# The last mixer taken tile by tile: output product inside the attention, tile 0 chosen first, tile 1's expert queries between the expert sums

### Which function is being tuned?

```python
def diff_attn_core(q, k, v, lam):
    s = jnp.einsum('bqhid,bkhid->bhiqk', q, k).astype(jnp.float32) * (HEAD_DIM ** -0.5)
    pr = jax.nn.softmax(s, axis=-1)
    a = pr[:, :, 0] - lam * pr[:, :, 1]
    return jnp.einsum('bhqk,bkhe->bqhe', a.astype(v.dtype), v)

def mixer_output(o, p, attn_g, lam_init, pool_w, pool_scale, conv_w, conv_out_w, w_out):
    attn = attn_out_norm(o, attn_g, lam_init)        # rms norm per head
    pool = pool_branch(...)
    conv = conv_branch(...)
    g = jax.nn.sigmoid(p[..., GATE_OFF:]).reshape(b, l, N_BRANCH, D_MODEL)
    merged = g[:, :, 0] * attn + g[:, :, 1] * pool + g[:, :, 2] * conv
    return merged @ w_out

def peer_ffn(x, w_q, sub_keys, u_emb, v_emb):        # 256 tokens x 8 heads x 16 experts
    q = (xc @ w_q).reshape(PEER_CHUNK, PEER_HEADS, 2, PEER_HALF)
    s = jnp.einsum('thid,hikd->thik', q, sub_keys)
    s1, i1 = lax.top_k(s[:, :, 0], PEER_TOPK)
    s2, i2 = lax.top_k(s[:, :, 1], PEER_TOPK)
    ...
    top_s, pos = lax.top_k(cand, PEER_TOPK)
    eidx = jnp.take_along_axis(cidx, pos, axis=-1)
    gate = jax.nn.softmax(top_s, axis=-1)
    u = u_emb[eidx]
    hid = jax.nn.gelu(jnp.einsum('td,thkd->thk', xc, u))
    return jnp.einsum('thk,thkd->td', gate * hid, v_emb[eidx])

# the last of the two layers: keys and values of the context, then the stream x alone
pkv = cn @ wl[:, K_OFF:POOL_OFF]                     # cn: normed context
o = blocked_diff_attn(q, concat([k, kc]), concat([v, vc]), lam)
h = h + mod[:, 2] * mixer_output(o, p, ...)
xn2 = modulate(rms_norm(h, norm2_g[l]), mod[:, 3], mod[:, 4])
h = h + mod[:, 5] * peer_ffn(xn2, peer_wq[l], peer_keys[l], peer_u[l], peer_v[l])
```

### What does the change do?

- Last attention: ACT also squares each head's output and sums it (`accum_out`) as it copies it, in place of DVE's multiply and reduce over a whole tile; the mean is taken and the gate applied for tile 0 at units 11 and 12, before at 11 and 14.
- `w_out` of the last mixer no longer goes through the weight buffers: it is loaded whole into the ring of the expert rows once the rows of the stage before are used. The output product of tile 0 is put inside the attention, at step 16 of 19.
- After the attention: tile 0's sum and norm, then queries, sub-keys and choice of tile 0; the output product of tile 1 follows the first group of tile 0's queries, its norm follows the first choice. Tile 1's four groups of queries come between the first expert sums, eight sums ahead of each.
- The second half of the query weights is loaded into work memory of its own after the last attention product, so that both tiles can use it.
- The context's norm is done tile by tile, tile 0 before the last expert rows of the stage before are added, and its keys (`k3`) are computed tile by tile.

```diff
-O_STATS_AT, O_ROOT_AT, O_APPLY_AT = 11, 13, 14
+O_MEAN_AT, O_APPLY_AT, WO_AT = 11, 12, 16
 VALUES_AFTER = 3
...
         out.append(((f"pk{r}", 0), "peer_keys", l, 0, 128, None))
-        quarters(f"wo{r}", "w_out", l, 0)
+        if r != 2:
+            quarters(f"wo{r}", "w_out", l, 0)
...
     def peer(r, l):
-        halves(f"pq{r}", "peer_wq", l, 0, 2 * D)
+        halves(f"pq{r}", "peer_wq", l, 0, D if r == 2 else 2 * D)
...
         OT = wk(0, KD, S)
+        OT_2 = [acc[:, :].rearrange("p (k s) -> p k s", k=KD), wk(0, KD, P)]
+        QUERY_LATE = [[wk(1024, 2, 512), wk(2048, 2, 512)], [wk(3072, 2, 512), wk(4096, 2, 512)],
+                      [wk(12288, 2, 512), wk(13312, 2, 512)], [wk(5120, 2, 512), acc[:, :].rearrange("p (k c) -> p k c", k=2)]]
...
         out_stored = sem("out_stored")
+        wo_landed, late_landed = sem("last_out_weights_landed"), sem("late_query_weights_landed")
...
-            def attention(s, units, scores, turns, values, between=None):
+            def attention(s, units, scores, turns, values, between=None, first=None):
...
                 for u in range(len(units) + late):
+                    if first:
+                        first(u)
                     if u < len(units):
...
+                def context_ready(t):
+
+                    input_turned(3, t)
+                    for g in range(2):
+                        pe.wait_ge(*at("read", "xnT", ("m", 3), t, g))
+
...
                         tile_by_tile(f"q{r}", xnT, ("q", r), input_ready)
+                    elif n == "k" and r == 3:
+                        tile_by_tile("k3", CNT, ("k", 3), context_ready)
                     else:
...
                     rows_of(f"g0{r}", xnT, ("g0", r))
-                    turn_norm(("m", 3))
-                    wait_norm(("m", 3))
                     qkv(3, "kv")
...
-                attention(r, M_UNITS[r], scores, turns, values, modulate if r == 0 else None)
                 def merged_turned(t):
...
+                def keys_turned():
+                    i, w = weights(f"pk{r}", 0, 16, 128)
+                    for g in range(GROUPS):
+                        b = rot(("keysT", r, g))
+                        for j in range(4):
+                            ins = pe.transpose(PS[:, b, j * P:(j + 1) * P], w[:, 4 * g + j, :], ident)
+                        done(ins, "keysT", r, g)
+                    release(i)
+
                 if r == 2:
-                    merged_turned(0)
-                else:
-                    rows_of(f"g0{r}", xnT, ("g0", r))
-                    branches(r)
-                i, w = weights(f"pk{r}", 0, 16, 128)
-                for g in range(GROUPS):
-                    b = rot(("keysT", r, g))
-                    for j in range(4):
-                        ins = pe.transpose(PS[:, b, j * P:(j + 1) * P], w[:, 4 * g + j, :], ident)
-                    done(ins, "keysT", r, g)
-                release(i)
-                if r != 2:
-                    for t in range(T):
-                        merged_turned(t)
+                    attention(r, M_UNITS[r], scores, turns, values, None, lambda u: out_tile(0) if u == WO_AT else None)
+                    state["banks"] = list(range(2, 8))
+                    keys_turned()
+                    return
+
+                attention(r, M_UNITS[r], scores, turns, values, modulate if r == 0 else None)
+                rows_of(f"g0{r}", xnT, ("g0", r))
+                branches(r)
+                keys_turned()
+                for t in range(T):
+                    merged_turned(t)
                 out_w = []
                 for t in range(T):
-                    if r == 2 and t:
-                        merged_turned(t)
                     for g in range(2):
...
+            def out_tile(t):
+
+                pe.wait_ge(*at("merged", 2, t))
+                turn(MERGEDS[2][:, t, :], ("oT", 2, t), KD)
+                for g in range(2):
+                    pe.wait_ge(*at("read", "oT", 2, t, g))
+                pe.wait_ge(wo_landed, 64)
+                banks = [rot(("wo", 2, t, n)) for n in range(2)]
+                for kk in range(KD):
+                    for n, b in enumerate(banks):
+                        ins = pe.matmul(PS[:, b, :], OT_2[t][:, kk, :], ring[:, kk, 512 * n:512 * n + 512], start=(kk == 0), stop=(kk == KD - 1))
+                        if kk == KD - 1:
+                            done(ins, "wo", 2, t, n)
+                    if kk < KD - 1:
+                        done(ins, "wo_row", t, kk)
+                same("pe", "product", "wo_row", t, KD - 1)
+
             def peer_front(r):
-                if r:
+                if r == 1:
                     state["banks"] = state["banks"][2:]
...
+
+                if r == 2:
+                    def late(g):
+                        pe.wait_ge(late_landed, 16 * 2 * len(QUERY_LATE))
+                        return [], lambda kk, a, b: QUERY_LATE[2 * (g - 2) + kk // 4][kk % 4 // 2][:, kk % 2, a:b]
+
+                    of = []
+                    for g in range(GROUPS):
+                        of.append(halves("pq2", 2 * g) if g < 2 else late(g))
+                        if g == 0:
+                            turned(0)
+                            normed(0)
+                        queries(0, g, of[g][1])
+                        subkeys(0, g)
+                        if g == 0:
+                            out_tile(1)
+                    turned(1)
+                    normed(1)
+                    state["banks"] = [2, 3, 4, 5]
+                    for g in range(GROUPS):
+                        sum_rows(HEAD_PAIR // GROUPS)
+                        queries(1, g, of[g][1])
+                        release(*of[g][0])
+                        subkeys(1, g)
+                    return
...
             peer_front(2)
-            for t in range(T):
-                sum_rows(len(SUMS[2, t]))
+            sum_rows(len(SUMS[2, 0]) - HEAD_PAIR)
+            sum_rows(len(SUMS[2, 1]))
             assert state["w"] == len(W) and state["summed"] == len(PE_ITEMS)
...
+
+            def load_last_out():
+
+                first = ITEMS.index((2, "u", 0, 0))
+                for m in range(first - NG, first):
+                    sp.wait_ge(*used_wait(m))
+                for q in range(4):
+                    v = DR["w_out_2"][1].rearrange("(k p) n -> p k n", p=P)[:, 2 * q:2 * q + 2, :]
+                    sp.dma_start(ring[:, 2 * q:2 * q + 2, :], v).then_inc(wo_landed, 16)
+
+            def load_late_queries():
+
+                sp.wait_ge(*at("product", "O", 2, len(M_UNITS[2]) - 1))
+                v = DR["peer_wq_2"][1].rearrange("(k p) n -> p k n", p=P)
+                for i, parts in enumerate(QUERY_LATE):
+                    c, k = 512 * (2 + i // 2), KD // 2 * (i % 2)
+                    for j, dst in enumerate(parts):
+                        sp.dma_start(dst, v[:, k + 2 * j:k + 2 * j + 2, c:c + 512]).then_inc(late_landed, 16)
...
                 ("k3", 0): [(load_rows, "ag_2")],
-                ("pk2", 0): [(load_rows, "m2_2")],
-                ("wo2", 0): [(load_rows, "n2_2", "sc2_2", "sh2_2")],
+                ("pk2", 0): [(load_last_out,), (load_rows, "m2_2", "n2_2", "sc2_2", "sh2_2")],
             }
...
                 sp.dma_start(slot[:, 0:k * c].rearrange("p (k c) -> p k c", k=k), v).then_inc(w_landed[i % NW], 16)
+            load_late_queries()
             sp.wait_ge(*at("h_peer", 2, T - 1))
...
                     pool.wait_ge(*used_wait(m - NG))
+                if (r, kind, t) == (2, "u", 0) and k < NG:
+                    pool.wait_ge(*at("product", "wo_row", T - 1, m % NG))
                 if kind == "gate":
...
                     for t in range(T):
+                        if (n, r, t) == ("k", 3, 1):
+                            put_turned(("xnT", ("m", 3), 1), KD, CNT, 1)
                         for m in range(2):
...
                     branches(r)
-                    norm(("m", 3), H["c"], [("h_peer", 0, T - 1), ("g2_merged", r)])
+                    tile_norm(("m", 3), H["c"], 0, ("g2_merged", r))
                     for t in range(T):
...
                               "read", "g0", r, t, n)
-                    norm_turn(("m", 3))
+                    put_turned(("xnT", ("m", 3), 0), KD, CNT, 0)
+                    tile_norm(("m", 3), H["c"], 1, ("h_peer", 0, T - 1))
                     heads_in(3, "kv", l)
...
                         act.wait_ge(*at("product", "O", r, n))
+                        if r == 2:
+                            A(act.activation(E[:, 128 * (n % 8):128 * (n % 8) + 128], bank("O", r, n)[:, 0:P], ACT.Square,
+                                             scale=head_scale[:, n % 4, 0:1], accum_out=gss[:, qt, h:h + 1]))
                         A(act.activation(OS[r][:, qt, h * P:(h + 1) * P], bank("O", r, n)[:, 0:P], ACT.Copy,
                                          scale=head_scale[:, n % 4, 0:1]), "read", "O", r, n)
```

(101 more changed lines are left out.)

### What did one profiled run look like?

How to read it: one execution, slowest core, us unless ns; L and a number is a source line. 1 busy time by engine, 2 the same in 40 slices (tenths; PEclk the granted TensorE clock), 3 DMA queues, 4 the chain that set the end, 5 groups by cost and what they waited for, 6 DMA issues and landing times.

```text
span 3559.8 us, 31303 instructions
## 1 busy us (share of the span) xinstructions
PE 2836.4 (80%) x10826; PEld 1533.4 (43%) x10826; DVE 2232.1 (63%) x4437; ACT 604.7 (17%) x1456; POOL 1614.1 (45%) x1556
## 2 busy tenths in 40 slices
PE   5999998878877999947677766899998957767766
PEld 3557587546333575732222222347545822222222
DVE  1421179997678666796666664587646776666644
ACT  1320011223113101111111111110015111111111
POOL 0000024325537554456666666545400266666665
PEclk8999999887999999969999999999999989999999
DMA  7654479988889889989999999799951699999998
GB/s 262 207 209 152 171 248 338 315 301 321 333 310 323 319 329 350 351 318 373 370 369 369 377 360 371 294 338 369 383 198 36 226 361 369 372 365 377 368 370 330
DMA packets 347192, 1112.98 MB, mean 313 GB/s; under 512 B 37155, under 2 KB 48611, under 8 KB 346140
## 3 DMA queue, kind: packets, MB, share of 16 engines
q0 software_dynamic: 223024, 811.71, 61.1%
q1 hardware_dynamic: 124012, 299.27, 23.4%
HBM read 1106.57 MB, written 4.29 MB: 312 GB/s over the span
## 4 chain that ended last, share of the span: by engine, by line
PE 43%; DVE 17%; POOL 15%; DMA 12%; issue 9%; ACT 2%; another core or an unknown queue 1%; SPq 0%; POOLq 0%; DVEq 0%; ACTq 0%
PE PS L599 19%; POOL ring L1256 15%; PE PS L558 14%; DMA ring<-in_peer_v,eidx 6%; DVE ring L1699 5%; DMA ring<-in_peer_u,eidx 4%; PE PS L683 3%; PE PS L995 2%; PE PS L621 2%; DVE acc L1705 1%; PE PS L704 1%; ACT work L1271 1%; DVE work L1790 1%; DVE work L1784 1%
## 5 line engine op out<-in xcount | busy, mean ns | idle before, releaser
L683 PE MATMUL PS<-ring,diag 128*128 128x512 f32 x1984 | 990.8, 624 | 499.8 <-DMA ring<-in_peer_v,eidx 330.3
L1256 POOL DMA_INDIRECT ring<-in_peer_u,eidx x768 | 808.7, 1053 | 1169.6 <-DVE work L2280 566.2
L1256 POOL DMA_INDIRECT ring<-in_peer_v,eidx x768 | 795.4, 1036 | 615.3 <-DVE acc L1705 201.8
L1699 DVE SCALAR_TENSOR_TENSOR ring<-ring,PS 128x1024 f32<-128x1024 f32 x512 | 620.9, 1217 | 436.4 <-DMA ring<-in_peer_u,eidx 399.6
L683 PEld LDWEIGHTS PS<-ring,diag 128*128 128x128 f32 x1984 | 345.5, 193 | 1132.6 <-issue 928.1
L599 PE MATMUL PS<-wring,xnT 128*128 128x512 f32 x1344 | 583.5, 596 | 2.8 <-ACT work L1271 1.6
L558 PE MATMUL PS<-xnT,wring 128*128 128x128 f32 (+1 forms) x2896 | 484.6, 329 | 23.5 <-issue 20.0
L558 PEld LDWEIGHTS PS<-xnT,wring 128*128 128x128 f32 x2896 | 442.9, 195 | 63.0 <-issue 23.2
L599 PEld LDWEIGHTS PS<-wring,xnT 128*128 128x128 f32 x1344 | 256.6, 191 | 323.1 <-issue 318.7
L1299 ACT ACTIVATE diag<-const,small 128x128 f32<-128x128 f32 x496 | 188.7, 398 | 987.8 <-PE PS L683 488.1
L1271 ACT ACTIVATE work<-PS 128x512 f32<-128x512 f32 (+4 forms) x333 | 180.8, 578 | 940.3 <-PE PS L599 386.2
(11 more groups left out here) (214 smaller groups left out, 2077.8 us busy)
## 6 DMA issues: line engine op xcount, KB each, us to landing
wring<-in_w_in SPq DMA_DIRECT2D x128, 1024.0 KB
wring<-in_w_mod SPq DMA_DIRECT2D x48, 1024.0 KB
wring<-in_peer_wq SPq DMA_DIRECT2D x24, 1024.0 KB
wring<-in_ab_w_in SPq DMA_DIRECT2D x13, 1024.0 KB
wring<-in_conv_out_w SPq DMA_DIRECT2D x12, 1024.0 KB
wring<-in_w_out SPq DMA_DIRECT2D x12, 1024.0 KB
ring<-in_peer_u,eidx POOLq DMA_INDIRECT x768
ring<-in_peer_v,eidx POOLq DMA_INDIRECT x768
```

The source lines that it names most:

```text
L683: ins = pe.matmul(PS[:, b + c, :], diag[:, state["summed"] % ND, :], ring[:, m % NG, 512 * c:512 * c + 512], start=(k == SUMS[r, t][0]), s ...
L1256: pool.indirect_dma_start(ring[:, m % NG, :], None, tables[kind], bass.IndirectOffsetOnAxis(ap=eidx[:, r % 2, t, k:k + 1], axis=0))\
L1699: v.scalar_tensor_tensor(out=slot, in0=slot, scalar=1.0, in1=row_input(t) if r else xn_peer[:, t, :], op0=ALU.mult, op1=ALU.mult, accum_ou ...
```

### What were the times without the change?

| | |
|---|---|
| time, median of 3 | 3567.36 us (3565.6 to 3571.96) |
| profiled execution | 3561.96 us, span 3559.8 us |
| PE busy | 2836.4 us (80%) |
| DVE busy | 2232.1 us (63%) |
| POOL busy | 1614.1 us (45%) |
| ACT busy | 604.7 us (17%) |
| gathers (queue q0) | 811.71 MB, 61.1% of the 16 DMA engines' span |
| weights and the rest (queue q1) | 299.27 MB, 23.4% |
| mean rate of all DMA | 313 GB/s |

### What was predicted before the run?

The prediction took the last expert stage to be bound by its gathers, with DMA share 0.96 at 362 GB/s. Its terms, 10 + 19 - 4 - 10 + 2, gave 17 us faster: 3550 us, between 3533 and 3565.

### What happened to the run time?

Change in run time: +0.74%.

The changed kernel takes 3594.81 us (median of 4 runs, 3590.53 to 3599.13) against 3566.48 us of the kernel before in the same series: a ratio of 1.0074, 95% interval [1.0055, 1.0093]. It is slower by about 28 us; 17 us faster was forecast. The profiled execution has a span of 3597.0 us.

A forecast was written before the change was run, and what follows sets the result against it.

The forecast's parts named there:

- The last stage is bound by its gathers: Last expert stage: DMA share 0.96 at 362 GB/s over its last 460 us, so the end moves with the first gathers.
- The context's keys begin about 10 us earlier: Before the context's key products on PE: with tile 0 normed ahead they start right after the gates, about 10 us earlier.
- The first choice comes another 19 us earlier: Output product to first expert choice: tile 0's product starts inside the attention, its queries skip waiting for tile 1; 19 us gained.
- Tile 1's norm between the first choices costs about 4 us: Between the first expert choices: about 8 us of added DVE work while DVE sets the pace; some 4 us lost.
- Each query group between the sums starves the transfers: First expert sums: tile 1's four groups each delay sums about 9 us, starving DMA about 2 to 3 us; 10 us total.
- Half of the query weights leaving the stage: Gather stage: half of the query weights no longer loaded there, giving back about 2 us.
- The strongest way to the other side: Last stage: queries between sums and DVE's added norm starve gathers 10 us per group, about 3575 us; slower had chance 0.08.

### Why the forecast of a faster kernel was wrong

The forecast was 3550 us, 17 us faster than before, in a range of 3533 to 3565; measured were 3594.81 us, 28 us slower. The main cause of the slowdown is where tile 1's four query groups were put on PE: between the first 32 expert sums, where each group stops the sums for 12.2 to 13.2 us and leaves the ring of expert rows without a free buffer. The gathers, which set the end of the kernel, fall behind by 36 us there. With nothing changed but that tile 1's queries (and ACT's copies for them) run ahead of the sums, where PE had been idle for 50 us, the kernel took 3560.0 us, level with the 3563.5 us of the kernel before in its series.

- The last stage is bound by its gathers, so the end moves with them: right. The lag of the gathers at their 500th (39.5 us) is within 2.3 us of the difference of the two spans (37.2 us), and over the changed kernel and its four variants the lags stand in the order of the times.
- The context's keys begin about 10 us earlier: right. PE's pause before them fell from 11.9 to 1.7 us.
- The first choice comes another 19 us earlier, as tile 0 goes ahead: the mechanism was right, the size too high. From the keys' start on, the first gather gained 14 us (178.2 us from there before, 164.1 us after). The output product of tile 0 starts 10.3 us sooner after the attention's start (52.4 us in place of 62.7). The squares on ACT were charged with 4 us, but don't show: the attention units still follow at 2.7 us. But from that product's start to the first choice only 3.2 us were saved (39.7 us in place of 42.9): the norm takes 11 us in place of 8, as ACT still has the copies of the last heads and a table load ahead of its root, PE stands idle for 5.0 us meanwhile, and its first query group takes 9.87 us and not 7.38.
- Tile 1's norm between the first choices costs about 4 us: mis-sized, 15 us of lead were lost there. What was charged was DVE's work; what counts is a wait that the order on ACT makes. ACT's sum of squares for tile 1 stood behind the copies of three query groups of tile 0, so DVE waited for 13.26 us and GpSimd for 16.64 us. With that one operation moved ahead of the third group's copy the wait was gone, and the kernel took 3580.8 us, 11 us less than the changed kernel, each counted from the kernel before in its own series.
- Each query group between the sums starves the transfers for 2 to 3 us, 10 us in all: this is the step that failed. It cost 36 us, 9 us a group. The estimate set a stop of 9 us against a full ring's 11 us of transfers; by these two figures nothing would starve, so the 2 to 3 us have no working. The first stop was 12.7 us: 10.1 us from the first to the last query product (2.2 us of it gaps for which the profile shows no cause), the wait for ACT's copy, the sub-keys, the copy behind them, and the next diagonal. And the reserve was smaller than the ring: `u` and `v` rows alternate in it, so GpSimd could issue only three more gathers after PE's last sum, the last at 2890.55 us. What was in flight ran out at about 2896 us, 8 us after the sum, and the transfers then stood at nearly nothing for 8 us, since the first sum behind the group has to end before GpSimd issues again (2902.93 us) and the refilled ring takes its own time (DVE gets its next row at 2909.67 us). The forecast also left out PE's time as a whole. With each query group cut into quarters, a group of eight sums, queries and sub-keys needs 23.9 us of PE at the full clock, against the 22.5 us in which the gathers bring the rows. In these pieces the kernel took 3572.4 us, and over the first 32 sums its gathers fell behind by 18 us. So the length of one stop makes about half of the 36 us, and some 5.6 us (1.4 us, four times; an estimate from this one profile) are work for which PE has no time there even when it is cut this way. The other 12 to 13 us come with waits of PE around the sub-keys and with sums at half the granted clock behind them; why PE waits there stays open.
- Half of the query weights leaving the stage gives back 2 us: no run isolates it.
- The strongest way to the other side was named rightly, queries and norm that starve the gathers, but at 8% and with the transfers' reserve counted too high. With its 10 us a group the forecast's own sum gives 3580 us (3550 + 30), not the 3575 it names.

The sum with the measured terms, in the gathers' lag: -10 (context) - 14 (tile 0 ahead) + 15 (ACT's order) + 36 (queries between sums) + 6 (behind the first 32 sums, spread over the rest of the stage; no run explains it, and with both stalls mended it was 2 us) = +33 us. The lag of the 500th gather, counted from the end of the mixer's gates, is 33.3 us (39.5 - 6.2, as the changed kernel's profile was 6.2 us late there); the medians differ by 28 us. With both repairs (tile 1's queries ahead of the sums, its sum of squares earlier on ACT) the time is near the forecast: 3548.9 us, ratio 0.9961 [0.9940, 0.9982], 15 us faster. That it comes so near is in part chance: the first gather came 24.7 us earlier, counted from the end of the mixer's gates, and not 29, and 10 of the 14 us lost behind it went in a gap that the forecast doesn't have.

### What carries over to other kernels?

- When an end-bound stream of transfers is fed by a ring in strict order, ask of every block of work put among its consumers how long the consumers stand still, waits for other engines included, and set that against what is in flight at that moment and not against the whole ring; here 12 to 13 us of standing still cost 9 us each time, and of eight buffers only four were a reserve for the consumer that stopped. Then ask whether the consumer has the time at all at the stream's pace; here it needed 23.9 us for what the stream brought in 22.5.
- Look for the idle time that the change itself opens: PE had 50 us free just ahead of the first sum, and with the same work put there the gathers fell behind by 1.6 us over the first 32 sums and not by 36.
- When work for a second tile is moved between work for the first, go through the program order of each engine that hands over; a 1 us operation placed behind copies that wait for PE held up DVE, and with it the ring, for 13 us.

### What did the runs show of the hardware beyond expectation?

A row gathered into an idle queue came into use about 5 us after its gather was issued: the `u` row issued at 2904.17 us was taken by DVE, which waited for it, at 2909.67 us, and the `v` row issued at 2902.93 us by PE at about 2907.7 us, in the fifth of the sums that begin at 2900.67. So each dry ring costs more than the pause in issuing that goes beyond the transfers in flight. The ACT squares (0.37 us each, and 0.20 us for reading out the sum) found room in an attention whose units follow at 2.7 us before and after. A wait of PE also has a price behind it: two sums took 6.59 us at a granted clock of 0.50 to 0.66, after PE had idled for 3.58 and 0.97 us, and 3.60 us at 1.00.
